# The output product of a decoder layer by seven block products in place of eight

**Profiler page.** The page is one execution under the profiler, slowest core; times in us unless marked ns, Lnnn a source line. Parts: engine busy times, 40 slices in busy tenths (PEclk is TensorE's granted clock), DMA queues, the critical chain, the costliest instruction groups (busy, mean ns, idle before and its releaser), DMA issues. The chain is left out here.

```text
span 1190.4 us, 21061 instructions
## 1 busy us (share of the span) xinstructions
PE 1120.5 (94%) x7790; PEld 679.9 (57%) x7790; DVE 555.3 (47%) x1299; ACT 407.6 (34%) x946; POOL 375.9 (32%) x443
## 2 busy tenths in 40 slices
PE   7899999999799999899999999999998989899898
PEld 4344444444477863455444657555566869687543
DVE  3676768332455731344222212666663464645510
ACT  4021212121466520322211422766663443544200
POOL 0464747000000000168433102555454625352000
PEclk9899999999799999999999999999999999999899
DMA  7444445738520998425668962402006967655901
GB/s 279 141 141 143 150 163 176 237 129 285 180 69 1 331 389 306 161 106 185 213 248 321 385 187 88 121 2 72 2 1 160 257 160 213 184 165 153 268 29 51
DMA packets 87063, 203.91 MB, mean 171 GB/s; under 512 B 9570, under 2 KB 37138, under 8 KB 85810
## 3 DMA queue, kind: packets, MB, share of 16 engines
q1 hardware_dynamic: 86962, 202.56, 52.1%
HBM read 189.75 MB, written 75.37 MB: 223 GB/s over the span
## 5 line engine op out<-in xcount | busy, mean ns | idle before, releaser
L1778 PE MATMUL bank<-region,lb_oT 128*128 128x512 f32 (+1 forms) x448 | 185.7, 569 | 0.4 <-DVE lb_oT L259 0.4
L1778 PEld LDWEIGHTS bank<-region,lb_oT 128*128 128x128 f32 x448 | 83.2, 190 | 87.0 <-issue 83.1
L510 PE MATMUL bank<-region,la_hT 128*128 128x512 f32 x160 | 72.8, 608 | 1.1 <-DMA region<-in_a_w_in 0.7
L2138 POOL TENSOR_TENSOR x<-cs_chunks_turned 128x496 f32<-128x496 f32 x32 | 40.0, 1250 | 99.5 <-ACT cs_chunks_turned L2225 54.2
L510 PE MATMUL bank<-region,pa_row_sums 128*128 128x512 f32 x160 | 70.6, 594 | 0.0
L510 PE MATMUL bank<-x,la_hT 128*128 128x512 f32 x160 | 70.5, 593 | 0.0
L745 POOL TENSOR_TENSOR pa_rstd<-pa_mean_square,consts 128x8 f32<-128x8 f32 (+1 forms) x27 | 46.8, 1733 | 73.6 <-DVE pa_mean_square L838 73.6
L2589 POOL TENSOR_SCALAR ab_probs<-ab_probs,ab_rec,lb_gates 128x128 f32<-128x128 f32 (+3 forms) x96 | 58.1, 618 | 33.9 <-DVE ab_rec L2635 33.7
L2223 DVE COPY cs_chunks_turned<-bank 64x512 f32<-64x512 f32 x64 | 43.7, 683 | 34.7 <-PE bank L2079 33.9
L2225 ACT ACTIVATE cs_chunks_turned<-bank 64x512 f32<-64x512 f32 x64 | 37.9, 593 | 64.1 <-PE bank L2079 63.9
L1096 POOL TENSOR_TENSOR la_z<-la_z,aa_rec 128x512 f32<-128x512 f32 x4 | 4.2, 1042 | 170.2 <-DVE aa_rec L1111 170.2
(11 more groups left out here) (383 smaller groups left out, 2230.0 us busy)
## 6 DMA issues: line engine op xcount, KB each, us to landing
region<-in_a_w_in SPq DMA_DIRECT2D x20, 1024.0 KB, 5.6
out_new_dil_s<-in_cache_dil SPq DMA_DIRECT2D x8, 2032.0 KB, 13.0
region<-in_cache_dil SPq DMA_DIRECT2D x13, 1024.0 KB, 13.0
region<-in_b_w_in SPq DMA_DIRECT2D x6, 2048.0 KB, 8.5
lb_qp<-in_cache_nsa_paged SPq DMA_DIRECT2D x32, 256.0 KB, 5.2
region<-in_cache_nsa_paged SPq DMA_DIRECT2D x32, 256.0 KB, 4.2
sb_sel_keys<-in_cache_nsa_paged SPq DMA_DIRECT2D x64, 128.0 KB, 3.4
sb_sel_values<-in_cache_nsa_paged SPq DMA_DIRECT2D x64, 128.0 KB, 4.1
```

The lines of the kernel that those rows point to most:

```text
L510: ins = nc.tensor.matmul(bank[:, :], rows_[:, k, i * P:(i + 1) * P], weights_[:, k, :], start=(first and k == 0), stop=(k == HK - 1), skip ...
L1778: ins = nc.tensor.matmul(U[u.v % 3][:, 0:n], hT[:, k, u.t * P:(u.t + 1) * P], weight_rows(u, k), start=(k == 0), stop=(k == KC - 1))
L2138: nc.gpsimd.tensor_tensor(later[:, :, 0:31], half[:, :, 0, 1:32], half[:, :, 1, 0:31], ALU.subtract).then_inc(m["diff"], 1)
```

**Old kernel.**

| | us |
|---|---|
| median of 3 runs | 1191.06 (1189.61 to 1192.34) |
| the profiled execution's own time | 1192.17 |
| span of the profile | 1190.4 |
| TensorE (PE) busy | 1120.5 (94%) |
| VectorE (DVE) busy | 555.3 (47%) |
| ScalarE (ACT) busy | 407.6 (34%) |
| GpSimd (POOL) busy | 375.9 (32%) |

**Task.**

```
def nsa_output(o_c, o_s, o_w, gates, z, w_out):
    o = (gates[:, :, 0, :, None] * o_c + gates[:, :, 1, :, None] * o_s
         + gates[:, :, 2, :, None] * o_w)
    N, T = o.shape[:2]
    return jnp.einsum('nte,ed->ntd', o.reshape(N, T, WIDTH_B) * jax.nn.silu(z), w_out)

    y = x + nsa_output(o_c, o_s, o_w, gates, z, w_out)   # in layer_b_prompt and layer_b_sample
```

**Change tried.**

```diff
@@ -2709,11 +2709,25 @@
                      fast=(w1_sum, second_diff, sb("odd_products", [P, 128])))
         STEPS_AFTER = (0, 1, 0, 1, 1, 1)
         QW = D // 4
-        UNITS = 2 * TILES
         UNITS_AFTER = (1, 0, 0, 1, 1, 0)
         rows = C.chunksT[0:NS, 0, 0:2, :, :].rearrange("p k m c -> p (k m c)")
-        s_w, s_st = S.lasting_sem("ob_w"), S.lasting_sem("ob_stored")
-        s_mm, s_y, s_smm, s_rows, s_sy = (S.sem("ob_" + n) for n in ("mm", "y", "sample_mm", "sample_rows", "sample_y"))
+        s_w, s_w2, s_st = S.lasting_sem("ob_w"), S.lasting_sem("ob_w_second"), S.lasting_sem("ob_stored")
+        s_smm, s_rows, s_sy = (S.sem("ob_" + n) for n in ("sample_mm", "sample_rows", "sample_y"))
+        s_p1, s_p2, s_p5, s_p6, s_p7, s_p3, s_p4 = (S.sem("ob_product" + n) for n in "1256734")
+        s_kept, s_pre = S.sem("ob_product1_kept"), S.sem("ob_product1_added")
+        s_c11, s_u2, s_u3, s_c22, s_c12, s_c21 = (S.sem("ob_" + n) for n in ("c11", "u2", "u3", "c22", "c12", "c21"))
+        s_t1, s_t2, s_t3, s_t4 = (S.sem("ob_weight_sum" + n) for n in "1234")
+        s_s1, s_s2, s_s3, s_s4 = (S.sem("ob_row_sum" + n) for n in "1234")
+        HK = KC // 2
+        top, bottom = slice(0, SEQ // 2), slice(SEQ // 2, SEQ)
+        A11, A12, A21, A22 = oT[:, HK:, top], oT[:, 0:HK, top], oT[:, HK:, bottom], oT[:, 0:HK, bottom]
+        B11, B12, B21, B22 = W_out[:, HK:, 0:512], W_out[:, HK:, 512:D], W_out[:, 0:HK, 0:512], W_out[:, 0:HK, 512:D]
+        T1, T2 = (space.rearrange("p (k e) -> p k e", k=HK) for space in sums)
+        T3, T4 = (sel["keys"][:, i].rearrange("p g e -> p (g e)").rearrange("p (k e) -> p k e", k=HK) for i in range(2))
+        S1 = A21
+        S2, S3, S4 = (C.chunksT[:, y, 2 * h:2 * h + 2, :, :].rearrange("p k m c -> p (k m c)").rearrange("p (k r) -> p k r", k=HK)
+                      for y, h in ((0, 1), (1, 0), (1, 1)))
+        first_product = [win["keys"][:, i, 0:2, :].rearrange("p a e -> p (a e)") for i in range(2)]
 
         def interleave(phases, step, unit, rest):
 
@@ -2756,7 +2770,7 @@
                         if j == 0:
                             sp.wait_ge(C.m["hm"], 2 * NB)
                         for k2 in range(2):
-                            sp.dma_start(W_out[k2 * DH:(k2 + 1) * DH, 4 * j:4 * j + 4, :], w[j, k2]).then_inc(s_w, 16)
+                            sp.dma_start(W_out[k2 * DH:(k2 + 1) * DH, 4 * j:4 * j + 4, :], w[j, k2]).then_inc(s_w if j else s_w2, 16)
 
                 def load_rows(n, part):
 
@@ -2791,12 +2805,24 @@
                             sp.dma_start(S.x[:, t, :], A["scratch_x"][t * P:(t + 1) * P, :]).then_inc(S.s_x_back, 16)
                     load_rows(2 * pair + 2, "values")
                     load_rows(2 * pair + 3, "values")
+                def store(t, half):
+                    cols = slice(half * 512, (half + 1) * 512)
+                    sp.dma_start(A["y_p"][0, t * P:(t + 1) * P, cols], S.x[:, t, cols]).then_inc(s_st, 16)
+                for i in range(2):
+                    sp.wait_ge(s_c11, i + 1)
+                    store(i, 0)
                 sp.wait_ge(s_sy, 1)
                 sp.dma_start(A["y_s"].rearrange("n t d -> (n t) d"), S.x[0:NS, TILES, :]).then_inc(s_st, 16)
-                for t in range(TILES):
-                    sp.wait_ge(s_y, 2 * t + 2)
-                    sp.dma_start(A["y_p"][0, t * P:(t + 1) * P, :], S.x[:, t, :]).then_inc(s_st, 16)
-                S.outs.append((s_st, 16 * (TILES + 1)))
+                for i in range(2):
+                    sp.wait_ge(s_c22, i + 1)
+                    store(2 + i, 1)
+                for i in range(2):
+                    sp.wait_ge(s_c12, i + 1)
+                    store(i, 1)
+                for i in range(2):
+                    sp.wait_ge(s_c21, i + 1)
+                    store(2 + i, 0)
+                S.outs.append((s_st, 16 * (2 * TILES + 1)))
 
             @block.tensor
             def _(pe):
@@ -2912,28 +2938,54 @@
                     pe.wait_ge(m["oc"], pair + 1)
                     nc.tensor.transpose(B[4][:, P:2 * P], out_rows[:, :], ident).then_inc(m["ot"], 1)
 
+                def product(bank, rows_, weights_, i, first, done):
+                    for k in range(HK):
+                        ins = nc.tensor.matmul(bank[:, :], rows_[:, k, i * P:(i + 1) * P], weights_[:, k, :], start=(first and k == 0),
+                                               stop=(k == HK - 1), skip_group_check=True)
+                    ins.then_inc(done, 1)
+
                 def unit(v):
-                    t, half = divmod(v, 2)
                     if v == 0:
-                        pe.wait_ge(s_w, 64)
+                        pe.wait_ge(s_w, 32)
                         pe.wait_ge(C.m["vc"], NB)
                         pe.wait_ge(C.m["kc"], NB)
-                    if v >= 2:
-                        pe.wait_ge(s_y, v - 1)
-                    for k in range(KC):
-                        ins = nc.tensor.matmul(B[6 + v % 2][:, :], oT[:, k, t * P:(t + 1) * P], W_out[:, k, half * 512:half * 512 + 512],
-                                               start=(k == 0), stop=(k == KC - 1))
-                    ins.then_inc(s_mm, 1)
+                        for i in range(2):
+                            product(B[6 + i], A11, B11, i, True, s_p1)
+                    elif v == 1:
+                        pe.wait_ge(s_w2, 32)
+                        for i in range(2):
+                            pe.wait_ge(s_kept, i + 1)
+                            product(B[6 + i], A12, B21, i, False, s_p2)
+                    else:
+                        pe.wait_ge(s_s1, 1)
+                        pe.wait_ge(s_t1, 1)
+                        for i in range(2):
+                            product(B[i], S1, T1, i, True, s_p5)
 
                 def rest(v):
+                    pe.wait_ge(s_s2, 1)
+                    pe.wait_ge(s_t2, 1)
+                    for i in range(2):
+                        product(B[2 + i], S2, T2, i, True, s_p6)
                     pe.wait_ge(m["o"], 4 * NPAIR)
                     for k in range(KC):
                         for j in range(4):
                             ins = nc.tensor.matmul(B[5][j * NS:(j + 1) * NS, 0:QW], oT[:, k, SEQ:TOK], W_out[:, k, j * QW:(j + 1) * QW],
                                                    start=(k == 0), stop=(k == KC - 1), skip_group_check=True)
                     ins.then_inc(s_smm, 1)
-                    for left in range(v, UNITS):
-                        unit(left)
+                    pe.wait_ge(s_s3, 1)
+                    pe.wait_ge(s_t3, 1)
+                    for i in range(2):
+                        pe.wait_ge(s_u2, i + 1)
+                        product(B[2 + i], S3, T3, i, False, s_p7)
+                    pe.wait_ge(s_s4, 1)
+                    for i in range(2):
+                        pe.wait_ge(s_c22, i + 1)
+                        product(B[i], S4, B22, i, False, s_p3)
+                    pe.wait_ge(s_t4, 1)
+                    for i in range(2):
+                        pe.wait_ge(s_u3, i + 1)
+                        product(B[2 + i], A22, T4, i, False, s_p4)
                 interleave((scores, lambda pair: None, lambda pair: None, turns, output, merge),
                            lambda y: (C.pe_products_first if y in behind_masks else C.pe_step)(pe, y), unit, rest)
 
@@ -3004,11 +3056,34 @@
                         ins = nc.scalar.activation(rows[:, j * QW:(j + 1) * QW], B[5][j * NS:(j + 1) * NS, 0:QW], ACT.Copy)
                     ins.then_inc(s_rows, 1)
                 nothing = lambda pair: None
-                interleave((scores, least, nothing, turns, nothing, nothing), step, nothing, rest)
+
+                def keep_product(pair):
+                    if pair == NPAIR - 1:
+                        for i in range(2):
+                            act.wait_ge(s_p1, i + 1)
+                            nc.scalar.activation(first_product[i], B[6 + i][:, :], ACT.Copy).then_inc(s_kept, 1)
+                interleave((scores, least, keep_product, turns, nothing, nothing), step, nothing, rest)
 
             @block.gpsimd
             def _(pool):
                 C.pool_program(pool)
+                pool.wait_ge(C.m["tr"], 8 * NB)
+                pool.wait_ge(s_w, 32)
+                nc.gpsimd.tensor_tensor(T1, B12, B11, ALU.subtract).then_inc(s_t1, 1)
+                pool.wait_ge(C.m["hm"], 2 * NB)
+                nc.gpsimd.tensor_tensor(S3, A11, A21, ALU.subtract).then_inc(s_s3, 1)
+                nc.gpsimd.tensor_tensor(S1, A21, A22, ALU.add).then_inc(s_s1, 1)
+                pool.wait_ge(s_s1, 1)
+                nc.gpsimd.tensor_tensor(S2, S1, A11, ALU.subtract).then_inc(s_s2, 1)
+                pool.wait_ge(s_t1, 1)
+                pool.wait_ge(s_w2, 32)
+                nc.gpsimd.tensor_tensor(T2, B22, T1, ALU.subtract).then_inc(s_t2, 1)
+                pool.wait_ge(m["tr"], NU * NPAIR)
```

(57 more changed lines are left out.)

**Estimate beforehand.** TensorE was taken to bound the kernel where the change acts, with nothing new on the path: 1191.1 - 7.0 - 0.9 - 0.5 = 1182.7 us. It predicted 1183 us, 1180.5 to 1189 in 8 cases of 10.

**Outcome.** About level: a run takes 0.17% more time than it did.

The changed kernel takes 1193.18 us (median of 16 runs, 1191.38 to 1195.05), the kernel before 1190.96 us (16 runs, 1188.22 to 1192.57): 1.0017 times as long, 95% interval 1.001 to 1.0025. The product has lost an eighth of its matmuls, and the kernel is a little slower.

What follows compares the result with a forecast made beforehand.

Steps and rivals of the forecast that it cites:

- seven block products for eight: Output products on TensorE at the kernel's end: eight blocks took 55.9 us, seven take 48.9, so 7.0 us less.
- the wait for the merged rows: TensorE's 0.9 us wait ahead of the sample rows, to be covered by the product that now stands there.
- the smaller last store: Last store at the kernel's end, half as large: worth perhaps 0.5 us.
- GpSimd's time: Eight sums on GpSimd, 30 us in all; from 1105 they end near 1136, before the first is needed at about 1140.
- So nothing new should stand on the path: GpSimd's sums, VectorE's six more additions and ScalarE's two copies add nothing to TensorE's path: 1182.7 us.
- strongest rival: Long GpSimd operations hold VectorE's SBUF work at probabilities and window's weights: two waits up to 5 us, 1193 us; slower: 0.08.

**Why the prediction was wrong.**

It forecast 1183 us, faster by 0.7%, and the kernel became 0.2% slower.

**What went right: the gain.** The step was that seven block products for eight take 7.0 us off TensorE, that the wait for the merged rows is covered (0.9 us) and that the smaller last store is worth 0.5 us. That is 8.4 us in all. With GpSimd's sums all but left out the changed kernel took 1183.05 us beside 1191.48 us for the kernel before, and with the same sums started some 20 us later (and six of VectorE's additions moved behind them) it took 1182.12 us beside 1190.99: gains of 8.4 and 8.9 us, so these terms were right to within a microsecond. In the latter run the seven products took 48.7 us in the chain (48.9 forecast), and from the last addition's end to the end of the span it was 2.6 us where the kernel before had 3.2.

**What went right: GpSimd's time.** The sums and differences of blocks that GpSimd makes were put at 30 us from 1105 on. They ran from 1105.10 to 1132.43 us, 27.3 us, and TensorE never waited for one.

**The step that failed: "So nothing new should stand on the path".** It looked at when GpSimd's results were needed and, in its sum, put at nothing what GpSimd's instructions keep others from doing. This is the main cause of the outcome: beside the sums, five small VectorE instructions in the last pair's scores, of 0.16 to 0.25 us each before, took 1.70 to 4.21 us, each until the sum beside it ended, and the copies that TensorE needs for these scores stand behind them in VectorE's order. The first output unit came 7.9 us later, and it took 1.6 us longer because the granted clock was 0.50 from 1125 to 1130 us, after TensorE had stood idle. That is 9.5 us against a gain of 8.4, some 1 us net; the medians differ by 2.2 us, the profiled spans by 0.5, and one profile of each kernel doesn't place what is left of the difference. The eight sums alone, added to the kernel before with its eight products, took it from 1191.48 to 1202.15 us; the changed kernel without them took 1183.05 us, not 1193.18.

**The other side was named, but at another place.** The prediction's strongest rival was that long GpSimd operations hold up VectorE's work between SBUF tiles, with 1193 us, and 1193.18 us was measured. Its mechanism was the right one; that its number was met is partly luck, since it placed two waits of up to 5 us at the weighing of the probabilities, and these two instructions took 0.77 and 0.50 us as before, since the sums had ended by then. The five that were held lie before it, in the scores, where no output unit covers a wait. The row with 0.77 us for the weighing, which the prediction had read, came from a stretch in which GpSimd was idle: it could not show a conflict, and so was no ground for giving the rival a small chance.

**Which instructions are held.** In the changed kernel's trace, beside a running sum: held were those with two SBUF tensors as inputs (the one-element multiplication 2.08 us, the block numbers masked by their score 1.90) and the scaling or comparing of 14 or 63 SBUF elements by a column (1.70, 2.39, 4.21). Not held were copies and additions with an input in PSUM (0.69), reductions over SBUF (0.17 for 14 elements, as before) and the reciprocal of one element (0.15).

The Trainium skill's page "SBUF — State Buffer" has this as a rule, in the sections "SBUF: two separate sides" and "Who interferes with whom": VectorE and GpSimd share a port pair as an exclusive lock, taken by VectorE instructions that use both ports or have two SBUF inputs (the latter only against a GpSimd instruction that reads SBUF), and the loser is fully blocked. The trace agrees: the sums read SBUF, and the five waits ended within 0.05 us of a sum's end. The page also says that whichever starts first holds the pair for the whole instruction. Here the measurement differs, and it decides: with the sums cut into short pieces one VectorE instruction waited 15.49 us across some 25 of them, so the wait was not bounded by one instruction.

**What to carry to other kernels.**

Before work goes to GpSimd, look not only for idle time on GpSimd but for what VectorE does in that time and who waits for it: here instructions with two SBUF inputs, or scaling or comparing SBUF by a column, were held until GpSimd's instruction ended, however small they were. Put long GpSimd work beside stretches in which VectorE reads PSUM or is off the path. In this kernel the same eight sums cost some 10 us in one place and nothing that could be seen 20 us later; cutting them into short pieces was no safe cure.

**What the runs showed of the hardware that was not expected.**

- With GpSimd's long sums cut into short pieces, a VectorE instruction of 0.16 us waited for a whole train of them: 15.49 us until the last piece had ended, in a run in which others had got in between pieces after 0.1 to 0.5 us. The same program took 1185 to 1186 us in three runs of ten and 1197 to 1204 us in the other seven.
- With the long sums, VectorE's stall was paid twice on TensorE. After 6.39 us of idleness TensorE's score matmuls took 1.06 us each in the records, where they took 0.59 to 0.62 before, at a granted clock of 0.50, and the unit behind them 8.64 us, not 7.06.
